# Threshold rounds, page shares and one transpose moved between the slots of a fused attention stage

## The chip, the cores and the metric

The kernel runs on one core of a Trainium2 chip. Its time is the device time in microseconds (us) of one execution; the kernel before took 3802.69, 3808.67 and 3809.89 us in three runs, a median of 3808.67 us. In the text PE is TensorE (its matrix unit; every f32 matmul of the program stands as two records in the trace), PEld its weight load, DVE is VectorE, ACT is ScalarE, POOL is GpSimd, and SP is the engine whose queue issues most of the transfers.

## The reference, cut to what matters

One layer with two groups of heads: group A does differential attention, group B picks 256 keys for each query by an indexer's score and attends only to them. A prompt of 1024 tokens and eight sample tokens over paged caches of 4096 tokens go through it.

```python
z = rmsnorm(x, pre_w) @ w_in                       # split into qa, ka, va, ga, qs, ks, vs, gs, qi, ki, wi
# group A, 8 heads: two softmaxes, their difference times the values
pr = softmax(s1) - lam * softmax(s2)
oa = rmsnorm(pr @ va, sub_w) * (1 - lam_init) * silu(ga)
# group B: indexer score, then the 256 best keys of each query
score = einsum('bqhs,bqh->bqs', relu(einsum('bqhd,bsd->bqhs', qi, ki)), wi)
score = where(k_pos <= q_pos, score, -inf)
_, idx = top_k(score, topk)
ob = softmax(qs . ks[idx]) @ vs[idx] * silu(gs)
x = x + rmsnorm(concat(oa, ob) @ w_out, post_w)
x = x + sigmoid(x @ w_pg + b_pg) * (p @ w_pe)
```

The 256th largest score of each query is found by bisection on the bits of the float: 31 rounds, each of which counts how many scores lie above a trial threshold.

## The kernel before, in words

The change lies in one stage of the program, from about 265 to 1752 us of the span. It works through nine slots, 0 to 8. In slot s the core projects the columns of head s of group A (in slot 8 those of group B's keys and values), does the prompt's attention of head s-1, scores the cached key pages of sample token s (slots 0 to 7), and sums the value pages of token s-1. Each slot has eight steps t = 0 to 7, one for each tile of 128 prompt tokens. Each engine has its own order, written out by hand; semaphores join them. There is no scheduler.

PE, in a step of slots 1 to 8: the score matmuls of tile t into PSUM tiles S[0] and S[1] (`scores`, L1291, L1294), two projection chunks of 16 matmuls each (`half`, L1258; chunk c is called twice, for its first and second eight), the transposes of the probabilities into TB (`probabilities`, L1302), the product with the values (`output`, L1311) and some value pages (`values`, L1330). The chunks and `output` share two PSUM tiles, Z[0] and Z[1]: before PE may start chunk c it waits until ACT has copied out what stood in that tile. Chunk 5 (the second one of t = 2) and chunk 6 (the first one of t = 3) both go to Z[1]. In slots 2 to 8 PE transposes the finished output of the head before in two halves, `stage(s, 0)` and `stage(s, 1)` (L1319), on either side of the second half of chunk 5. In slot 0 there are no attention steps: between its 16 chunks PE forms the indexer's scores (L1271), and inside chunk 15 it transposes queries and keys of head 0 (`turn(0)`, L1281) into S[0] and S[1].

ACT: `take` copies a chunk out of Z (L844, L846), `exps` does the softmax's exponentials (L887), `stage` copies a transposed half out of TB (L916) and issues the store to oT_d after the second (L919), `counts(s, r)` does one round of counting (L873, six ACTIVATEs of 384 to 1024 columns, each followed by the read of its accumulator), and `turned` copies S[0] and S[1] to qkT (L855), which frees both.

DVE: `page` multiplies a key page by the query (L973, unless POOL does it, for pages with p % 8 in 2, 5, 7: L805) and reduces the page before it (L977, L980); PAGES says how many pages stand in which step. `update` takes a round's counts, settles one bit and makes the next threshold (L1041 to L1043, L1022, L1023). `first_threshold` (L1029 to L1035 and the first trial) needs all indexer scores. `maxima` and `combine` serve the softmax, `natural` (L1113) the product with the values. After the last round `settle` (L1058 to L1073) and one `select(t)` for each t from 2 to 7 (L1079 to L1086) turn the thresholds into the mask.

ROUNDS_IN sets how many of the 31 rounds each slot does: the k-th round of a slot is counted by ACT in step k-1 and taken by DVE in step k. Where a count precedes a take in ACT's order, the take waits for it.

Of the kernel before, what the change touches and what calls it, by code (L numbers as in the profile page):

```python
# [20 lines left out]
NT = T // P  # L21
# [4 lines left out]
HA, HB, HKV = 8, 8, 2  # L26
# [57 lines left out]
def hymba_step(nc, x_prompt, x_sample, p_prompt, p_sample, cache_dk, cache_dv, cache_sk, cache_sv, cache_ik,  # L84
# [16 lines left out]
    with ctx:  # L101
# [469 lines left out]

        SLOTS = HA + 1
        POOL_PAGES = tuple(p for p in range(NPG) if p % 8 in (2, 5, 7))
        PAGES = {0: (3, 5, 5, 5, 4, 4, 3, 3)}
        PAGES.update({s: (0, 5, 5, 6, 4, 4, 5, 3) for s in range(1, HA)})
        VALUES = ((0, 0, 0), (0, 0, 4), (2, 0, 3), (2, 0, 3), (0, 2, 3), (0, 2, 3), (0, 2, 3), (0, 2, 1))
        ROUNDS_IN = (0,) + (4,) * (HA - 1) + (3,)
        FIRST_ROUND = [sum(ROUNDS_IN[:s]) for s in range(SLOTS + 1)]
        assert FIRST_ROUND[SLOTS] == 31
        PAIRS = [(t, q) for t in range(2, NT) for q in range(2)]  # L580
# [83 lines left out]
        with nc.Block() as block:  # L664
# [165 lines left out]
            def _(act):  # L830
# [17 lines left out]
                def turned(s):  # L848

                    if s == HA:  # L850
                        act.wait_ge(d_sel, 1)
                    for j in range(2):
                        act.wait_ge(s_full[j], SN[s, "qk"])
                        dst = qkT[:, j, :] if s < HA else kTb[:, j * T:(j + 1) * T]
                        act.activation(dst, S[j][:, :], ACT.Copy).then_inc(s_free[j], 1)  # L855

                def relu(t, q):

                    for j in range(2):
                        act.wait_ge(s_full[j], SN[0, t, q])  # L860
                        act.activation(S[j][:, 0:(t + 1) * P], S[j][:, 0:(t + 1) * P], ACT.Relu).then_inc(a_rl[j], 1)
# [46 lines left out]
                def roots(s):  # L908

                    act.activation(ss8, ss8, ACT.Sqrt, scale=1.0 / HD, bias=eps).then_inc(a_sq, 1)  # L910
# [8 lines left out]
                        act.dma_start(oT_d[h, :, :], flat(v_of(h))).then_inc(st_o, 16)  # L919

                for c in range(2 * NT):
                    if c == 2 * NT - 1:
                        turned(0)
                    take(0, c)
                    if c < len(PAIRS):
                        relu(*PAIRS[c])
                for s in range(1, SLOTS):
                    for t in range(NT):
                        if t:
                            take(s, 2 * t - 1)  # L930
                            if t == 3 and s > 1:
                                stage(s, 1)
                            square(s, t - 1)
                        elif s > 1:
                            square(s - 1, NT - 1)
                        exps(s, t)
                        if t == 0:
                            if s > 1:
                                roots(s - 1)
                            for c in (14, 15):  # L940
                                b, n = ZP[s - 1, c]
                                act.wait_ge(z_free[b], n)
                            act.activation(sig, g_of(s - 1).rearrange("p (a t) d -> p a t d", a=2), ACT.Sigmoid).then_inc(a_eg, 1)
                        if t == 1:
                            act.wait_ge(d_sub, s)
                            act.activation(ex[:, :, :], ex[:, :, :], ACT.Exp, scale=SC_A).then_inc(a_e, 1)
                        take(s, 2 * t)
                        for f in range(parts(t)):
                            probabilities(s, t, f)
                        if t == 2 and s > 1:  # L950
                            stage(s, 0)
                        if t < ROUNDS_IN[s]:
                            counts(s, t)
                    turned(s)
                    take(s, 2 * NT - 1)
# [7 lines left out]
            def _(dve):  # L963
# [217 lines left out]
                for t in range(NT):  # L1181
                    for c in (2 * t, 2 * t + 1):
                        if c < len(PAIRS):
                            index_score(*PAIRS[c])
                        if c == len(PAIRS):
                            first_threshold()
                        half = PAGES[0][t] // 2 if c % 2 == 0 else PAGES[0][t] - PAGES[0][t] // 2
                        pages(0, at, at + half)
                        at += half
                        if c == 9:  # L1190
                            rotate(0)
                for s in range(1, SLOTS):
                    at = 0
                    for t in range(NT):
                        if t:
                            natural(s, t - 1)
                        elif s > 1:
                            natural(s - 1, NT - 1)
                        maxima(s, t)
                        if t == 0:  # L1200
                            if s > 1:
                                sample_products(s - 1)
                            largest(s)
                        first = min(1, PAGES[s][t]) if s < HA else 0
                        if first:
                            pages(s, at, at + first)
                            at += first
                        combine(s, t)
                        if t == 1:
                            sums(s)  # L1210
                        if t == 0:
                            if s > 1:
                                sample_columns(s - 1)
                                finish(s - 1)
                            diagonal(s)
                            gate(s)
                            shift(s)
                        if 1 <= t <= ROUNDS_IN[s]:
                            update(FIRST_ROUND[s] + t - 1)
                        if t == 1:  # L1220
                            more = min(2, PAGES[s][t] - first) if s < HA else 0
                            if more:
                                pages(s, at, at + more)
                                at += more
                                first += more
                            factors(s)
                        if s == HA:
                            if t == 3:
                                settle()
                                select(2)  # L1230
                            if t >= 3:
                                select(t)
                            if t == NT - 1:
                                dve.nop().then_inc(d_sel, 1)
                        elif PAGES[s][t]:
                            pages(s, at, at + PAGES[s][t] - first)
                            at += PAGES[s][t] - first
                        if t == 4:
                            rotate(s)
# [1188 lines left out]
```

## Time and profile before

| what | value |
|---|---|
| time, median of three runs | 3808.67 us (3802.69 to 3809.89) |
| time of the profiled execution | 3802.69 us |
| its span | 3801.1 us |
| PE busy | 3404.8 us, 90% of the span |
| DVE busy | 1520.5 us, 40% |
| ACT busy | 818.8 us, 22% |
| POOL busy | 645.9 us, 17% |
| granted PE clock, mean | 0.946 of full |

The span is the time from the first to the last instruction of the core; 1.6 us of the profiled execution lie outside it. PE is busy through almost the whole span: what counts is where it waits, and what it waits for. The granted clock is 1.0 at full rate and 0.5 at half.

### The profile page before, as it was taken

To read this page: it belongs to the slowest core of one execution; us is meant where nothing else is said; L and a number is where in the kernel's file an instruction comes from. 1 tells how busy PE (TensorE), PEld (TensorE's weight loads), DVE (VectorE), ACT (ScalarE), POOL (GpSimd) and SP (SyncE) were. 2 spreads that over 40 slices of the span, in tenths; PEclk is the share of its full clock that TensorE was granted. 3 is DMA by queue.
4 is the path that set the end of the run, shared out by engine and by line. 5 is a ranking of instruction groups with operands and counts; after the bars stand their busy time and mean duration, and the time that the engine had idled before them with its cause. 6 is when DMAs were issued, how large, how long until landed. Compare 5 with 4: busy or idle time off the path is not lost. (4 is left out here: it accounts for less than half of the span.)

```text
span 3801.1 us, 46411 instructions
## 1 busy us (share of the span) xinstructions
PE 3404.8 (90%) x17025; PEld 2314.7 (61%) x17025; DVE 1520.5 (40%) x2771; ACT 818.8 (22%) x1798; POOL 645.9 (17%) x736
## 2 busy tenths in 40 slices
PE   5869899999999999994395999999889999899999
PEld 3657777777777777773234777777744444444443
DVE  2028877777767777655561111111200002311111
ACT  4012324243332424321001222222300001100000
POOL 0005444443535444200003000000000000000000
PEclk9989999999999999997595999999999999999999
DMA  9775576776868677542002111110301111211110
GB/s 347 244 217 159 195 279 213 248 268 223 284 216 284 213 245 267 190 139 79 0 1 80 37 29 28 28 28 6 133 33 45 44 56 42 97 64 47 48 59 22
DMA packets 315389, 497.45 MB, mean 131 GB/s; under 512 B 26145, under 2 KB 211770, under 8 KB 314002
## 3 DMA queue, kind: packets, MB, share of 16 engines
q1 hardware_dynamic: 301520, 473.26, 37.7%
q0 software_dynamic: 9728, 12.60, 1.1%
q10 hardware_dynamic: 3922, 8.65, 0.6%
q8 instruction: 139, 2.28, 0.2%
q14 instruction: 80, 0.66, 0.1%
HBM read 466.55 MB, written 27.90 MB: 130 GB/s over the span
## 5 line engine op out<-in xcount | busy, mean ns | idle before, releaser
L1258 PE MATMUL Z<-W,hT 128*128 128x256 f32 x4608 | 1041.8, 384 | 15.2 <-DMA W<-in_w_in_dram 13.6
L1258 PEld LDWEIGHTS Z<-W,hT 128*128 128x128 f32 x4608 | 871.0, 192 | 136.1 <-DMA W<-in_w_in_dram 14.0
L2152 PE MATMUL S<-W,hT 128*128 128x512 f32 x1408 | 646.8, 598 | 8.4 <-DMA hT<-oT_d 8.4
L2152 PEld LDWEIGHTS S<-W,hT 128*128 128x128 f32 x1408 | 265.0, 191 | 356.2 <-issue 346.8
L977 DVE TENSOR_REDUCE sc<-big 128x16 f32<-128x1024 f32 x256 | 309.6, 1209 | 0.4 <-DVE isc L1014 0.3
L2152 PE MATMUL Z<-W,hT 128*128 128x512 f32 x640 | 304.6, 594 | 0.0
L811 POOL TENSOR_TENSOR kprod<-kib,qib 128x256 f32<-128x256 f32 x256 | 221.9, 871 | 382.2 <-DVE srel L980 354.2
L805 POOL TENSOR_TENSOR big<-big,qb 128x1024 f32<-128x1024 f32 x96 | 231.3, 2410 | 170.7 <-DMA big<-in_cache_diff_k_dram 170.6
L973 DVE TENSOR_TENSOR big<-big,qb 128x1024 f32<-128x1024 f32 x160 | 211.9, 1324 | 60.5 <-DMA big<-in_cache_diff_k_dram 58.2
L2152 PEld LDWEIGHTS Z<-W,hT 128*128 128x128 f32 x640 | 122.1, 191 | 154.1 <-issue 153.7
L1813 PE MATMUL Z<-W,hT 128*128 128x256 f32 x896 | 209.8, 395 | 0.0
L1813 PE MATMUL DB<-W,hT 128*128 128x256 f32 x896 | 198.8, 380 | 0.0
L1330 PE MATMUL DB<-big,ex 128*4 128x256 f32 (+1 forms) x2112 | 142.4, 383 | 60.5 <-DMA big<-in_cache_diff_v_dram 60.2
L1813 PEld LDWEIGHTS Z<-W,hT 128*128 128x128 f32 x896 | 176.4, 200 | 25.2
L1813 PEld LDWEIGHTS DB<-W,hT 128*128 128x128 f32 x896 | 168.1, 190 | 21.7
L1983 DVE SCALAR_TENSOR_TENSOR vg<-Z,small,vg 128x128 f32<-128x128 f32 x64 | 22.4, 351 | 359.2 <-PE Z L1865 359.0
L873 ACT ACTIVATE vg<-isc,small 128x384 bf16<-128x384 f32 (+1 forms) x186 | 163.9, 881 | 5.8 <-DVE small L1023 0.8
L794 POOL DMA_DIRECT2D kib<-in_cache_idx_k_dram x256 | 139.9, 547 | 147.8 <-issue 141.6
L1093 DVE TENSOR_REDUCE small<-S 128x1 f32<-128x256 f32 (+7 forms) x128 | 90.9, 752 | 150.8 <-PE S L1294 150.8
L887 ACT ACTIVATE e<-S,small 128x256 f32<-128x256 f32 (+7 forms) x128 | 93.6, 736 | 227.8 <-issue 214.0
L1330 PEld LDWEIGHTS DB<-big,ex 128*4 128x4 f32 (+1 forms) x2112 | 40.9, 85 | 125.0 <-DMA big<-in_cache_diff_v_dram 79.5
L1835 PE MATMUL S<-big,qkT 128*128 (+3 forms) x288 | 91.9, 416 | 19.9 <-ACT qkT L1901 19.9
(540 smaller groups left out, 3375.5 us busy)
## 6 DMA issues: line engine op xcount, KB each, us to landing
big<-in_cache_diff_k_dram SPq DMA_DIRECT2D x256, 512.0 KB, 6.2
big<-in_cache_diff_v_dram SPq DMA_DIRECT2D x256, 512.0 KB, 5.5
W<-in_w_in_dram SPq DMA_DIRECT2D x27, 2048.0 KB, 9.9
W<-in_w_in_dram SPq DMA_DIRECT2D x52, 1024.0 KB, 7.4
W<-in_w_ple_gate_dram SPq DMA_DIRECT2D x16, 1024.0 KB, 5.1
W<-in_w_out_dram SPq DMA_DIRECT2D x12, 1024.0 KB, 5.1
kib<-in_cache_idx_k_dram POOLq DMA_DIRECT2D x256, 32.0 KB, 3.7
hT<-oT_d SPq DMA_DIRECT2D x3, 2048.0 KB, 21.7
```

The source lines that it names most:

```text
L794: pool.dma_start(kib[:, j % 2, q, :], ci[ds(ids[q], 1), :, :].rearrange("o p d -> (o p) d")).then_inc(i_rdy[j % 2], 16)
L805: pool.tensor_tensor(ring_k[u % 4], ring_k[u % 4], qb[:, :], ALU.mult).then_inc(k_mul[u % 4], 1)
L811: pool.tensor_tensor(kprod[:, u % 2, :, :], kib[:, j % 2, :, :], spread(qib[:, h, :], 1, 4), ALU.mult).then_inc(q_rdy[u % 2], 1)
L873: act.activation(junkb(s, r)[:, 0:w], score(t), ACT.Sign, scale=-1.0, bias=thrf[:, t:t + 1], accum_out=ssum[:, t:t + 1]).then_inc(a_cnt, 1)
L887: act.activation(e12[:, j, 0:n], S[j][:, 0:n], ACT.Exp, scale=SC_A, bias=nmx[:, t, j:j + 1], accum_out=rsum[:, t, j:j + 1]).then_inc(s_fre ...
L973: dve.tensor_tensor(ring_k[p % 4], ring_k[p % 4], qb[:, :], ALU.mult).then_inc(k_mul[p % 4], 1)
L977: dve.tensor_reduce(sc[:, u, :], ring_k[u % 4].rearrange("p (g d) -> p g d", d=64), AX.X, ALU.add).then_inc(k_used[u % 4], 1)
L1258: mm = pe.matmul(Z[b][:, 0:CW], hT[:, k, t * P:(t + 1) * P], W[:, w, k, :], start=(k == 0), stop=(k == KT - 1))
L1330: mm = pe.matmul(DB[32 * g:32 * g + 4, 0:256], ex[0:r, v, 4 * g:4 * g + 4], ring_v[v % 3][0:r, 256 * g:256 * g + 256], start=(v == 0), sto ...
L1813: mm = pe.matmul(PB[t % 2][:, 0:CW], hT[:, k, t * P:(t + 1) * P], W[:, u, k, :], start=(k == 0), stop=(k == KT - 1))
L1835: pe.matmul(S[j][:, lo:hi], qkT[:, u, t * P:n], kTb[:, ds((m // 2) * T + lo, hi - lo)], start=True, stop=t < 2 and not own)
L2152: mm = pe.matmul(b, hT[:, k, t * P:(t + 1) * P], Wr[:, k, :], start=(k == 0), stop=(k == KT - 1))
```

## The change

Four edits, all inside the stage with the nine slots:

- Two of the 31 rounds move from slot 8 to slot 0: slot 0 has two, slots 1 to 7 four as before, slot 8 one. ACT counts them behind `take(0, 14)` and `take(0, 15)`; DVE takes both after all of slot 0's pages.
- ACT's `turned(0)` moves from ahead of `take(0, 15)` to behind the last count of slot 0.
- In slots 2 to 8 ACT copies both transposed halves in step t = 2, ahead of that step's count; before, the second half stood behind `take(s, 5)` in step t = 3.
- Slot 0's pages are spread differently over its steps (32 in all, as before), and `settle` and the selects of slot 8 start at t = 1, with one select in each step from t = 2, instead of `settle` and two selects in t = 3.

```diff
-        PAGES = {0: (3, 5, 5, 5, 4, 4, 3, 3)}
+        PAGES = {0: (3, 4, 4, 4, 4, 4, 4, 5)}
...
-        ROUNDS_IN = (0,) + (4,) * (HA - 1) + (3,)
+        ROUNDS_IN = (2,) + (4,) * (HA - 1) + (1,)
...
                 for c in range(2 * NT):
-                    if c == 2 * NT - 1:
-                        turned(0)
                     take(0, c)
                     if c < len(PAIRS):
                         relu(*PAIRS[c])
+                    if c >= 2 * NT - ROUNDS_IN[0]:
+                        counts(0, c - 2 * NT + ROUNDS_IN[0])
+                turned(0)
...
                             take(s, 2 * t - 1)
-                            if t == 3 and s > 1:
-                                stage(s, 1)
                             square(s, t - 1)
...
                         if t == 2 and s > 1:
-                            stage(s, 0)
+                            for f in range(2):
+                                stage(s, f)
                         if t < ROUNDS_IN[s]:
                             counts(s, t)
...
+                for r in range(ROUNDS_IN[0]):
+                    update(r)
                 for s in range(1, SLOTS):
...
                         if s == HA:
-                            if t == 3:
+                            if t == 1:
                                 settle()
-                                select(2)
-                            if t >= 3:
+                            if t >= 2:
                                 select(t)
```

The first place is ACT between slots 0 and 1 (Z is a projection chunk, isc the indexer's scores, S the turned queries and keys). Here are the end of the second new count and what follows it; ahead of these rows stand the first count, the copy of chunk 15 and the rest of the second:

```order
+L873 ACTIVATE vg,small<-isc,small 128x768
+L873 ACTIVATE vg,small<-isc,small 128x896
+L873 ACTIVATE vg,small<-isc,small 128x1024
 L855 ACTIVATE qkT<-S 128x1024 x2
-L846 ACTIVATE vg<-Z 128x2x128
 L887 ACT_TABLE_LOAD
```

The two copies of L855 now come behind two counts and the copy of chunk 15.

On DVE at the end of slot 0 (the pages' reduction ends, slot 1's maxima begin) stand the two updates, the first of which waits for the first count and the second for the second:

```order
 L980 TENSOR_REDUCE srel<-kprod 128x4
+L1041 TENSOR_TENSOR small<-small 128x8
+L1042 TENSOR_SCALAR small<-small 128x8
+L1043 TENSOR_TENSOR small<-small 128x8
+L1022 TENSOR_SCALAR small<-small 128x8
+L1023 TENSOR_TENSOR small<-small 128x8
```

The updates stand behind every page of slot 0 and ahead of slot 1's first instruction.

The third place is ACT in step t = 2 of slots 2 to 7 (L916 copies a transposed half, L873 is the count, L844 the copy of chunk 5 that frees Z[1]). Before:

```order
L916 ACTIVATE vg<-TB 128x512
L873 ACTIVATE vg,small<-isc,small 128x384
L873 ACTIVATE vg,small<-isc,small 128x512
L873 ACTIVATE vg,small<-isc,small 128x640
L873 ACTIVATE vg,small<-isc,small 128x768
L873 ACTIVATE vg,small<-isc,small 128x896
L873 ACTIVATE vg,small<-isc,small 128x1024
L844 ACTIVATE qk<-Z 128x256
L916 ACTIVATE vg<-TB 128x512
L919 DMA oT_d<-vg 128x1024
L905 ACTIVATE sqj,small<-Z,small 128x128
```

And in the changed kernel:

```order
L916 ACTIVATE vg<-TB 128x512 x2
L919 DMA oT_d<-vg 128x1024
L873 ACTIVATE vg,small<-isc,small 128x384
L873 ACTIVATE vg,small<-isc,small 128x512
L873 ACTIVATE vg,small<-isc,small 128x640
L873 ACTIVATE vg,small<-isc,small 128x768
L873 ACTIVATE vg,small<-isc,small 128x896
L873 ACTIVATE vg,small<-isc,small 128x1024
L844 ACTIVATE qk<-Z 128x256
L905 ACTIVATE sqj,small<-Z,small 128x128
```

The second copy of L916, and with it the store, moved from behind to ahead of the count. PE's order is the same in both kernels.

## Rows read from the trace of the kernel before

**Rows 1.** The page, part 1: busy us, share of the span, instructions
```profile
PE 3404.8 (90%) x17025; PEld 2314.7 (61%) x17025; DVE 1520.5 (40%) x2771; ACT 818.8 (22%) x1798; POOL 645.9 (17%) x736
```

**Rows 2.** Waits of PE, 300 to 1500 us: total us, times, longest us
```profile
PE DB L1330 <- DMA big<-in_cache_diff_v_dram: 52.5, 27, 5.0
```

**Rows 3.** Timeline of PE, slots 0 to 1: start, us, instruction [idle before it]
```profile
405.76 3.62 PE L1258 MATMUL Z<-W,hT 128*128 128x256 f32 x16
409.31 0.49 PE L1291 MATMUL S<-qkT 64*128 64x128 f32 x4
...
421.98 0.38 PE L1364 MATMUL DB<-ident,small 128*16 128x128 f32 x1 [4.89 <-DVE small L1152]
```

**Rows 4.** Timeline of DVE and POOL, end of slot 0 and one update of slot 1
```profile
399.34 0.17 DVE L1023 TENSOR_TENSOR small<-small 128x8 int32<-128x8 int32 x1
...
409.22 6.67 DVE L973 TENSOR_TENSOR big<-big,qb 128x1024 f32<-128x1024 f32 x1
...
420.18 0.47 DVE L1093 TENSOR_REDUCE small<-S 128x1 f32<-128x128 f32 x2
...
440.59 0.16 DVE L1041 TENSOR_TENSOR small<-small 128x8 f32<-128x8 f32 x1
...
441.39 0.17 DVE L1023 TENSOR_TENSOR small<-small 128x8 int32<-128x8 int32 x1
...
408.80 2.35 POOL L805 TENSOR_TENSOR big<-big,qb 128x1024 f32<-128x1024 f32 x1
```

**Rows 5.** Groups of DVE by form, 300 to 420 us: busy us, mean ns
```profile
L977 DVE TENSOR_REDUCE sc<-big 128x16 f32<-128x1024 f32 x30 | 36.4, 1212 | 0.4 <-DVE isc L1014 0.3
L973 DVE TENSOR_TENSOR big<-big,qb 128x1024 f32<-128x1024 f32 x18 | 31.6, 1755 | 0.8 <-DVE isc L1014 0.7
L980 DVE TENSOR_REDUCE srel<-kprod 128x4 f32<-128x256 f32 x30 | 12.3, 411 | 1.5 <-POOL kprod L811 1.5
```

**Rows 6.** Timeline of ACT, end of slot 0
```profile
400.76 0.38 ACT L846 ACTIVATE vg<-Z 128x256 f32<-128x256 f32 x1 [7.26 <-PE Z L1258]
405.09 1.94 ACT L855 ACTIVATE qkT<-S 128x1024 f32<-128x1024 f32 x2 [3.94 <-PE S L1281]
```

**Rows 7.** Timeline of ACT, slot 7, steps 2 and 3
```profile
1469.07 0.60 ACT L916 ACTIVATE vg<-TB 128x512 f32<-128x512 f32 x1 [3.40 <-PE TB L1319]
1469.57 0.60 ACT L873 ACTIVATE vg<-isc,small 128x384 bf16<-128x384 f32 x1
...
1475.47 0.36 ACT L844 ACTIVATE qk<-Z 128x256 f32<-128x256 f32 x1
1475.73 0.58 ACT L916 ACTIVATE vg<-TB 128x512 f32<-128x512 f32 x1
...
1476.73 0.37 ACT L905 ACTIVATE sqj<-Z,small 128x128 bf16<-128x128 f32 x1 [0.42 <-ACT vg L916]
```

**Rows 8.** Timeline of PE, slot 7, steps 2 and 3
```profile
1468.43 0.60 PE L1319 MATMUL TB<-ident,vg 128*128 128x128 f32 x4
...
1472.33 0.60 PE L1319 MATMUL TB<-ident,vg 128*128 128x128 f32 x4
...
1476.00 0.29 PE L1294 MATMUL S<-causal,identb 128*128 128x128 bf16 x2
1476.13 7.12 PE L1258 MATMUL Z<-W,hT 128*128 128x256 f32 x32
```

**Rows 9.** Timeline of PE, fourth value page of slots 1 and 7, and what follows
```profile
454.49 1.04 PE L1330 MATMUL DB<-big,ex 128*4 128x256 f32 x8 [5.03 <-DMA big<-in_cache_diff_v_dram]
...
465.75 1.05 PE L1330 MATMUL DB<-big,ex 128*4 128x256 f32 x16
...
1455.04 0.61 PE L1330 MATMUL DB<-big,ex 128*4 128x256 f32 x8 [3.04 <-DMA big<-in_cache_diff_v_dram]
...
1463.62 1.05 PE L1330 MATMUL DB<-big,ex 128*4 128x256 f32 x16
```

**Rows 10.** Timeline of PE, slot 8, step 4
```profile
1669.22 3.72 PE L1258 MATMUL Z<-W,hT 128*128 128x256 f32 x16 [1.09 <-ACT sqj L905]
1673.58 0.66 PE L1302 MATMUL TB<-ident,e 128*128 128x128 f32 x4 [0.64 <-DVE e L1105]
```

**Rows 11.** Busy time by window: PE, PEld, DVE, ACT, POOL, PEclk, DMA share, GB/s
```profile
452.00:464.00 12.00, 9.51 (x43) 7.25 (x44) 9.49 (x15) 1.69 (x6) 6.05 (x4) 0.72 0.92 351
1455.00:1464.00 9.00, 8.96 (x58) 7.09 (x62) 7.02 (x15) 1.51 (x5) 4.23 (x4) 1.00 0.95 365
```

## The prediction

> **What bounds the kernel now.** I read the page's busy shares first: PE is busy for 90% of the span, DVE for 40%, ACT for 22% [rows 1]. A low share of ACT does not say that moving its work is free; it says that only its order can hurt. Next I read PE's waits in the stage of the nine slots. Apart from one wait at the seam of slots 0 and 1, nearly all of PE's idle time there is for value pages, 52.5 us in 27 waits between 300 and 1500 us [rows 2]. No other engine holds PE up in slots 2 to 7 by more than fractions of a microsecond. So the change can win little there, and what it can lose depends on how late ACT now frees a tile that PE needs. For that I read the timelines of ACT and PE side by side at the two places where ACT's order changes: the seam of slots 0 and 1 [rows 3, 4, 6] and step 2 of a middle slot [rows 7, 8].
>
> **The seam of slots 0 and 1.** Before, PE finishes slot 0's last chunk half, issued at 405.76, and goes on with slot 1's scores at 409.31, since `turned(0)` had emptied S[0] and S[1] from 405.09 on, for 1.94 us [rows 3, 6]. Only at 421.98 does PE do the transpose of the sample's maxima, after 4.89 us of waiting for DVE, which closes slot 0's pages at 420.18 [rows 3, 4]. PE was thus ready for that transpose at 421.98 - 4.89 = 417.1, 7.8 us after the scores began.
>
> Now `turned(0)` stands behind both counts, and the second count needs the threshold that `update(0)` makes, which stands behind all of slot 0's pages on DVE. That is a chain PE has no way around, because its next instructions are the scores into S.
>
> - First count: chunk 14 is copied at 400.76 [rows 6] and the first threshold is ready at 399.5 [rows 4]. One count takes from 1469.57 to 1475.47, 5.9 us [rows 7]. It ends by 407.1 and is hidden, since DVE is busy with pages for much longer.
> - DVE's pages: before, six pages and the closing reduction stood behind the first threshold; now nine. The first threshold cannot move forward by three pages, since it needs the last indexer scores; only one multiply of about 1.2 us is gone ahead of it, because one of the two pages between is now POOL's. The three extra pages are three reductions of 1.212 us, three of 0.411 us and two multiplies at the mean of 1.755 us, 8.4 us together [rows 5]. DVE ends its pages at 420.2 + 8.4 - 1.2 = 427.4.
> - `update(0)`: its five small steps span 440.59 to 441.39 plus 0.17, 1.0 us [rows 4]: 428.4. Second count, 5.9 us: 434.3. `turned(0)`, 1.94 us and some 0.1 us to get to PE: scores start at 436.4, where they stood at 409.31. PE stands idle for about 27 us.
> - The transpose of the maxima is due 7.8 us after the scores, 444.2. DVE's maxima and the sample's maximum need 2 us behind the scores and are not late any more, so the old wait of 4.89 us does not come on top; it is the same time, counted in the difference 444.2 - 421.98 = 22.2 us.
>
> Part of it comes back. The transfers of slot 1 start some 7 us later but PE's need for them 22 us later, so the wait of 5.03 us for the fourth value page should shrink to the 3.04 us of slot 7, and with it part of the slow stretch behind it: -2.0 and -1.2 us [rows 9]. PE then resumes at its low clock after a long idle stretch; the nearest row says that up to 2.7 us are lost after a wait (below), but the old 4.89 us wait already paid for a part of this: +0.5 us. Seam together: 22.2 - 2.0 - 1.2 + 0.5 = +19.5 us. Bounds: if none of the three pages meets the kind of stretched multiply that took 6.67 us at 409.22 [rows 4], and that one does not recur, DVE is 7 us earlier and the seam costs about 12; with one more such multiply and the full slow stretch it costs about 27.
>
> What that stretched multiply is: it began 0.4 us after a POOL multiply of 2.35 us on the same tile [rows 4]. The Trainium skill, "SBUF — State Buffer", section "Who interferes with whom", states that a DVE instruction with two SBUF inputs contends with a GpSimd instruction that reads SBUF, and that whoever comes second blocks. By this rule each of the two further DVE multiplies among the pages behind the threshold is a further chance of such a block, while the reductions are free of it; I have it in the sum only through the mean of 1.755 us, and one whole block more would make the total 5.4 us longer. The rule speaks against spreading pages into this tail.
>
> **Step 2 of slots 2 to 7.** Before, ACT copies the first transposed half at 1469.07, starts the count at 1469.57, and copies chunk 5 at 1475.47, done at 1475.83 [rows 7]. PE starts chunk 6, which needs the same tile, at 1476.13, directly behind its score matmuls [rows 8]. The cover is only about 0.2 us: the count ends just in time. Now ACT must wait for the second transposed half. PE transposes it at 1472.33 [rows 8]; the copy follows a transpose by 0.64 us, as 1468.43 to 1469.07 shows, so 1472.97. From the start of the second copy to the next ACTIVATE, with the store's issue between, it is 1475.73 to 1476.73, 1.0 us [rows 7]. The count starts at 1473.97 instead of 1469.57, 4.4 us late, and so does the copy of chunk 5. Less the 0.2 us of cover, PE waits 4.2 us ahead of chunk 6. All else in steps 3 to 7 hangs on PE's chunks, so ACT and DVE shift along and give nothing back. The step looks alike in each of these six slots: 6 x 4.2 = +25.2 us. Slot 8 has no count in step 2 any more, so nothing is late there; slot 1 has no such transpose.
>
> Could the waits for value pages absorb it? They follow PE's own release of a three-page ring, so they move with PE. At most the DVE pages that gate SP's queue catch up; I take nothing for it and keep 1 us a slot as a bound.
>
> A wait of PE also costs clock. After 5.03 us of waiting the granted clock fell to 0.72 over 452 to 464 us, and the work from 454.49 to 465.75 took 11.26 us; after 3.04 us the clock stayed at 1.00 and the same work took 8.58 us, from 1455.04 to 1463.62 [rows 9, 11]. The price lies between 0 and 2.7 us; on a straight line, 4.2 us of waiting cost 1.6 us. 6 x 1.6 = +9.6 us, bounds 0 and 16.
>
> **Slot 8.** `settle` and two selects in one step hold `natural` up, for which PE waits 1.09 and 0.64 us [rows 10]. Spread out, they fit under PE's chunks: -1.7 us. The last select ends where it did, so the stage's end does not move otherwise. The two counts that leave slot 8 were hidden and give nothing. Rounds in slots 1 to 7 are as many as before, and the store issued earlier is awaited by nobody who is late.
>
> **Sum.** 19.5 + 25.2 + 9.6 - 1.7 = +52.6 us on the profiled execution of 3802.69 us (span 3801.1 us and 1.6 us around it): 3855.3 us. That execution is the fastest of three, 6.0 us under the median of 3808.67 us; I add half of that distance and forecast 3858 us.
>
> **Rivals.** (1) ACT's wait does not reach PE: the stall in step 3 lets value pages land and PE's later waits shrink by as much. For it: 52.5 us of such waits are there to be eaten. Against it: the ring has three pages, and its releases are PE's own. Then only the seam stays: 3802.7 + 19.5 - 1.7 = 3820 to 3826 us. (2) Both places cost their upper bounds: a further blocked multiply at the seam and the full slow stretch after each wait, 27 + 25.2 + 16 - 1.7 = +66 us, about 3872 us. (3) Faster: the selection of slot 8 is what counts, and the pages spread later in slot 0 cost nothing. For it, the two waits of slot 8 are real; the price is -1.7 us and at most twice that with the slow clock behind them, 3799 to 3805 us. It decides only if the second count is over before 407 us, and DVE would have to make its threshold ahead of its pages; it is written behind them. (4) No change: the seam's and slot 8's shifts cancel, which needs a seam below 2 us.
>
> **Chances.** Forecast 0.80, rival (1) 0.07, (2) 0.08, (3) 0.03, (4) 0.02. A measurement of this kernel can tell about 0.2% (7.6 us) from no change. Faster 0.03, same 0.03, slower 0.94. Low end: seam 12, waits 6 x 3.2, no slow stretch, slot 8 twice 1.7: +28, 3830 us. High end: +66, from the slowest of the runs: 3876; rounded outward, 3828 to 3880 us.
>
> **What would show it.** At the seam: ACT's L855 copies near 434 us, and one PE idle of about 27 us before the first L1291 of slot 1, put down to ACT qkT. In slots 2 to 7: a PE wait of about 4.2 us before L1258, released by ACT's copy of qk, six times, and the two L916 copies 3.9 us apart with the count behind. In slot 8: no wait for sqj. The forecast is wrong if the six waits are missing, if they come with equally fewer waits for value pages, or if `turned(0)` comes before 425 us.

## The result and the profile after

The changed kernel takes 3867.53 us, median of four runs (3865.37 to 3871.03), beside 3809.09 us for the kernel before in the same set: 1.0158 times as long, interval 1.0141 to 1.0176. A second set gave 1.0148 (1.0127 to 1.0168). The forecast of 3858 us missed the median by 9.5 us; 3867.5 lies inside the range of 3828 to 3880, and nearer to the 3872 us of rival (2) than to the forecast.

The changed kernel's profiled execution took 3868.42 us, with a span of 3866.8 us: 65.7 us more than the span before. The numbers of lines behind the edits rise by one: L1258 of before is L1259 now, L1291 is L1292. The page, part 1, answers to [rows 1]:

```profile
PE 3425.2 (89%) x16995; PEld 2328.5 (60%) x17025; DVE 1517.2 (39%) x2771; ACT 819.8 (21%) x1798; POOL 644.7 (17%) x736
```

PE has the same work but is 20.4 us longer busy. That is not more matmuls (30 fewer were recorded), it is the same ones at a lower clock: the mean granted clock fell from 0.946 to 0.937. The rest of the 65.7 us are waits. Three of the largest groups of PE's waits in the changed kernel, those that the stage of the nine slots can change (total us, times, longest):

```profile
PE DB L1331 <- DMA big<-in_cache_diff_v_dram: 60.5, 32, 3.6
...
PE S L1292 <- ACT qkT L855: 25.7, 1, 25.7
PE Z L1259 <- ACT qk L844: 23.6, 6, 4.1
```

The second and the third are new. The waits for value pages are as many and as long as before, 60.5 us against 60.2 us in 32 waits over the whole program: the new waits were not absorbed by them.

**The seam of slots 0 and 1.** The timeline of PE, which answers to [rows 3] (start, us, instruction, idle before it):

```profile
406.04 3.62 PE L1259 MATMUL Z<-W,hT 128*128 128x256 f32 x16
435.39 0.80 PE L1292 MATMUL S<-qkT 64*128 64x128 f32 x4 [25.73 <-ACT qkT L855]
436.12 0.40 PE L1295 MATMUL S<-causal,identb 128*128 128x128 bf16 x2
436.31 8.91 PE L1259 MATMUL Z<-W,hT 128*128 128x256 f32 x32
445.06 0.27 PE L1365 MATMUL DB<-ident,small 128*16 128x128 f32 x1
```

The scores of slot 1 start 26 us later than before, and the two chunk halves behind them took 8.91 us instead of some 7.1, at the lower clock. DVE's timeline there, which answers to [rows 4]:

```profile
398.43 0.17 DVE L1023 TENSOR_TENSOR small<-small 128x8 int32<-128x8 int32 x1
...
415.48 6.66 DVE L973 TENSOR_TENSOR big<-big,qb 128x1024 f32<-128x1024 f32 x1
...
426.42 0.15 DVE L1041 TENSOR_TENSOR small<-small 128x8 f32<-128x8 f32 x1
...
415.06 2.34 POOL L805 TENSOR_TENSOR big<-big,qb 128x1024 f32<-128x1024 f32 x1
...
418.72 2.33 POOL L805 TENSOR_TENSOR big<-big,qb 128x1024 f32<-128x1024 f32 x1
```

The first threshold is 0.9 us earlier, and one multiply is stretched to 6.66 us again, behind a POOL multiply that began at 415.06. Then ACT's timeline, which answers to [rows 6]:

```profile
409.70 0.38 ACT L846 ACTIVATE vg<-Z 128x256 f32<-128x256 f32 x1 [2.37 <-PE Z L1259]
427.42 0.61 ACT L873 ACTIVATE vg<-isc,small 128x384 bf16<-128x384 f32 x1 [17.34 <-DVE small L1023]
...
433.33 1.92 ACT L855 ACTIVATE qkT<-S 128x1024 f32<-128x1024 f32 x2
```

ACT sits for 17.34 us in front of the second count; `turned(0)` is queued behind it, and PE behind that. Only 5.9 us of the 25.7 us are the count itself.

**Step 2 of slots 2 to 7.** ACT and PE in slot 3, which answer to [rows 7, 8]:

```profile
830.01 0.60 ACT L916 ACTIVATE vg<-TB 128x512 f32<-128x512 f32 x1 [3.29 <-PE TB L1320]
830.64 0.35 ACTq L919 DMA_DIRECT2D oT_d<-vg  x1
831.04 0.61 ACT L873 ACTIVATE vg<-isc,small 128x384 bf16<-128x384 f32 x1 [0.43 <-ACT vg L916]
...
836.96 0.36 ACT L844 ACTIVATE qk<-Z 128x256 f32<-128x256 f32 x1
```

```profile
833.05 0.29 PE L1295 MATMUL S<-causal,identb 128*128 128x128 bf16 x2
837.37 9.79 PE L1259 MATMUL Z<-W,hT 128*128 128x256 f32 x32 [4.03 <-ACT qk L844]
847.09 1.05 PE L1331 MATMUL DB<-big,ex 128*4 128x256 f32 x16
```

The copy of chunk 5 ends at 837.32 and PE starts chunk 6 at 837.37. The chunk then takes 9.79 us, where 7.12 us stood before [rows 8]; the mean granted clock over it is 0.73, and 1.00 over the 7.12 us. In the six slots the chunk behind this wait took 8.86, 9.79, 9.85, 9.69, 9.79 and 9.76 us: 15.0 us over six times 7.12.

**Slots 2 to 7 as a whole**, from the transposes at the end of slot 1 to those at the end of slot 7: time, busy us of PE, PEld, DVE, ACT, POOL, granted clock, share of the transfers, GB/s. Before, then after:

```profile
578.70:1574.30 995.60, 946.13 (x6068) 750.86 (x6067) 732.55 (x1117) 356.28 (x804) 449.76 (x494) 0.99 0.73 248
```

```profile
592.90:1643.20 1050.30, 974.99 (x6069) 768.16 (x6067) 735.57 (x1117) 357.23 (x804) 448.23 (x494) 0.96 0.69 235
```

The six slots grew by 54.7 us; PE is busy 28.9 us longer with 6068 and 6069 recorded matmuls, and waits 25.8 us longer. So in this pair of traces more than half of the growth is the clock, whose mean fell from 0.99 to 0.96 of full. Outside them, the stretch from slot 0's transposes to slot 1's (404.0 to 578.7 before, 404.3 to 592.9 after) grew by 13.9 us, and slot 8 got 1.9 us shorter (163.2 to 161.3).

### The profile page after: what moved, and what is told of

Its sections match the earlier page's. It is cut to its first block and busy times, and to the rows that moved or that the text cites. A ratio compares the mean times of both kernels' runs of the same rounds, so it can differ in the third digit from the quotient of the medians.

```text
span 3866.8 us, 46383 instructions
## 1 busy us (share of the span) xinstructions
PE 3425.2 (89%) x16995; PEld 2328.5 (60%) x17025; DVE 1517.2 (39%) x2771; ACT 819.8 (21%) x1798; POOL 644.7 (17%) x736
## 5 line engine op out<-in xcount | busy, mean ns | idle before, releaser
L1259 PE MATMUL Z<-W,hT 128*128 128x256 f32 x4608 | 1061.0, 389 | 37.7 <-ACT qk L844 23.6
L1259 PEld LDWEIGHTS Z<-W,hT 128*128 128x128 f32 x4608 | 884.4, 195 | 165.0 <-ACT qk L844 26.0
L2153 PEld LDWEIGHTS Z<-W,hT 128*128 128x128 f32 x640 | 121.5, 190 | 153.0 <-issue 152.6
L1814 PE MATMUL Z<-W,hT 128*128 128x256 f32 x896 | 210.2, 395 | 0.3 <-issue 0.3
L1331 PE MATMUL DB<-big,ex 128*4 128x256 f32 (+1 forms) x2112 | 143.3, 385 | 60.7 <-DMA big<-in_cache_diff_v_dram 60.5
L1814 PEld LDWEIGHTS Z<-W,hT 128*128 128x128 f32 x896 | 176.6, 200 | 25.7 <-issue 0.5
L873 ACT ACTIVATE vg<-isc,small 128x384 bf16<-128x384 f32 (+1 forms) x186 | 164.0, 881 | 24.9 <-DVE small L1023 17.3
L1292 PE MATMUL S<-qkT 64*128 64x128 f32 (+3 forms) x576 | 91.7, 446 | 28.1 <-ACT qkT L855 25.7
```

The costliest lines, as they stand in the source:

```text
L873: act.activation(junkb(s, r)[:, 0:w], score(t), ACT.Sign, scale=-1.0, bias=thrf[:, t:t + 1], accum_out=ssum[:, t:t + 1]).then_inc(a_cnt, 1)
L1259: mm = pe.matmul(Z[b][:, 0:CW], hT[:, k, t * P:(t + 1) * P], W[:, w, k, :], start=(k == 0), stop=(k == KT - 1))
L1292: pe.matmul(S[j][:, lo:hi], qkT[64 * j:64 * j + 64, 0, t * P:n], qkT[64 * j:64 * j + 64, 1, lo:hi], start=True, stop=(hi < n))
L1331: mm = pe.matmul(DB[32 * g:32 * g + 4, 0:256], ex[0:r, v, 4 * g:4 * g + 4], ring_v[v % 3][0:r, 256 * g:256 * g + 256], start=(v == 0), sto ...
L1814: mm = pe.matmul(PB[t % 2][:, 0:CW], hT[:, k, t * P:(t + 1) * P], W[:, u, k, :], start=(k == 0), stop=(k == KT - 1))
L2153: mm = pe.matmul(b, hT[:, k, t * P:(t + 1) * P], Wr[:, k, :], start=(k == 0), stop=(k == KT - 1))
```

## The experiments

The two theories at the start: (A) two orders on ACT cost all of it, the one at the seam and the one in step 2, each with the slow clock that follows its wait; (B) the seam shifts the slots against the transfers, and part of the growth of slots 2 to 7 comes from that shift. The sets of runs were taken on several chips; ratios are to the kernel before on the same chip, with their 95% intervals; 0.001 is 3.8 us.

**1. The changed kernel without the move of the second half**

```diff
                             take(s, 2 * t - 1)
+                            if t == 3 and s > 1:
+                                stage(s, 1)
                             square(s, t - 1)
...
                         if t == 2 and s > 1:
-                            for f in range(2):
-                                stage(s, f)
+                            stage(s, 0)
```

> The changed kernel with the copy of the second transposed half (and its store) back behind the copy of chunk 5, in step 3; the rounds, pages, turned(0) and settle stay moved. Theory A (the copy of chunk 5 comes late because the count now stands behind the second transposed half, and this one wait with the slow clock that follows it is all of the 54.7 us that slots 2 to 7 grew by): the six waits of PE before chunk 6 are gone, slots 2 to 7 are back at some 995 us together, the time is 3867 - 55 = about 3812 us, 3810 to 3822. Rival B (part of the growth, in particular the slow stretches at the value pages of steps 1, 5 and 6, comes from the seam having shifted the slots against the transfers): the six waits go, but 10 to 25 us stay, 3825 to 3840 us.

Measured: 1.0046 (1.0029 to 1.0063), 17.5 us over before; median 3824.75 us. The six waits are gone, PE's groups in slots 2 to 7 are back to the value pages:

```profile
PE DB L1332 <- DMA big<-in_cache_diff_v_dram: 49.5, 25, 3.4
PE S L1293 <- PE DB L1332: 2.0, 6, 0.3
```

and the windows of slots 2 to 7 say:

```profile
595.90:1602.70 1006.80, 955.23 (x6069) 756.86 (x6067) 722.29 (x1116) 356.82 (x804) 450.35 (x494) 0.98 0.72 246
```

Against this kernel the changed one spends 43.5 us more in slots 2 to 7: 23.7 us of waiting, which are the six waits of 23.6 us, and 975.0 - 955.2 = 19.8 us of longer busy time. The ratios say the same: 1.0158 - 1.0046 is 42.7 us, and 38.9 us with the second set. The edit is worth some 41 us, not the 55 that the first pair of traces showed. The time, 3825, lies at the edge of what rival B gave, 3 us above theory A's range, so this experiment alone does not decide between the two.

**2. The move of the second half alone**, applied to the kernel before: the diff of experiment 1 turned around.

> The kernel before with one edit: both transposed halves are copied in step 2, ahead of the count, in slots 2 to 8. Here slot 8 keeps its count in step 2. Theory A: six waits of 3.9 us, and a seventh in slot 8, each with a slow stretch; 9 us a slot, 3809 + 55 + 9 = about 3872 us, 3860 to 3876. Rival B: only the wait and the stretch right behind it, 3.9 + 2.7 us a slot, 3809 + 46 = 3855 us or less.

Measured: 1.0116 (1.0099 to 1.0133), 44.2 us. PE waits for chunk 5's copy in all seven slots, 4.0 us each. With no shift at the seam at all, the edit costs 6.3 us a slot here, and 41 / 6 = 6.8 us a slot in the changed kernel. Theory A's expectation was 20 us too high, as it took 9 us a slot from one pair of traces, and the time fell inside what rival B had given (3855 us or less). What decides against B are the lengths of slots 2 to 7 in the traces. With the early copy they took 1050.3, 1045.4 and 1045.9 us in the three traces with a late seam (the changed kernel twice, and experiment 4) and 1044.1 us here, without one. Without the early copy they took 1006.8, 999.9 and 997.6 us behind a late seam (experiments 1, 3 and 8) and 995.6, 1003.4 and 1015.2 us without (the kernel before and the two traces of experiment 9). The seam moves neither group by more than traces of one kernel differ among themselves.

```profile
575.90:1620.00 1044.10, 969.77 (x6069) 766.04 (x6068) 728.13 (x1117) 357.06 (x804) 447.07 (x494) 0.96 0.69 237
```

Here too PE's busy time in slots 2 to 7 is long, 969.8 us, at a mean clock of 0.96.

**3. The changed kernel with step 2's count behind the copy of chunk 5**

```diff
-                        if t < ROUNDS_IN[s]:
+                        if t < ROUNDS_IN[s] and not (t == 2 and s > 1):
                             counts(s, t)
...
                             take(s, 2 * t - 1)
+                            if t == 3 and s > 1 and ROUNDS_IN[s] > 2:
+                                counts(s, 2)
                             square(s, t - 1)
```

> The changed kernel, with the count of step 2 put behind the copy of chunk 5 in slots 2 to 7; both halves are still copied early and the store still goes early. Theory A: what costs is only that chunk 5's copy is late, so the six waits vanish and the time is that of e1_no_stage_move within 5 us, near 3812 us. Rival D (the early second copy or the early store is what costs, through TB or the transfers): the time stays above 3850 us. A third outcome, the exponentials of step 3 now late by 6 us behind the count, would show as a wait of PE for the probabilities of step 3 of 0 to 2 us a slot, 3812 to 3830 us.

Measured: 1.0046 (1.0032 to 1.0060), median 3823.45 us, the same as experiment 1. Both halves are still copied early and the store still goes early; only the copy of chunk 5 is in time again. Rival D falls: the early copy and the early store cost nothing that can be measured. PE's waits over slots 2 to 7:

```profile
PE DB L1333 <- DMA big<-in_cache_diff_v_dram: 47.5, 24, 3.5
PE S L1294 <- PE DB L1333: 2.0, 6, 0.3
PE TB L1305 <- DVE e L1107: 0.2, 1, 0.2
```

The late exponentials of step 3, which I had feared, cost PE nothing: the one wait of 0.2 us for the probabilities has a match of 0.3 us in the kernel before.

**4. The changed kernel with turned(0) in its old place**

```diff
                 for c in range(2 * NT):
+                    if c == 2 * NT - 1:
+                        turned(0)
                     take(0, c)
...
-                turned(0)
```

> The changed kernel with turned(0) back in its old place ahead of the copy of chunk 15; both counts of slot 0 stay. PE can then run slot 1's scores and its first two chunks at once, as before. Theory A for the seam (PE's wait of 25.7 us is the chain pages, update, count, turned): the wait of 25.7 us is gone, but DVE reaches slot 1's maxima only behind its second update, at 434.5 us; the transpose of the maxima is then at about 436.5 instead of 445.1, so the seam gets 8 to 9 us shorter and the time is 3867 - 9 = 3858 us. Rival (the place of turned(0) is all that costs at the seam): it gets back to 422 us, 22 us shorter, 3845 us.

Measured: 1.0143 (1.0126 to 1.0160), median 3861.59 us; by the ratios that is 6 us below the first set of the changed kernel and 2 us below the second. The intervals overlap, so the time alone does not tell them apart. The trace does:

```profile
405.86 1.91 PE L1283 MATMUL S<-ident,qk 128*128 128x128 f32 x16
...
411.79 7.14 PE L1260 MATMUL Z<-W,hT 128*128 128x256 f32 x32
437.51 0.38 PE L1366 MATMUL DB<-ident,small 128*16 128x128 f32 x1 [18.57 <-DVE small L1153]
```

The chunk halves run early, as before the change, and PE then waits 18.57 us for DVE's maxima, which stand behind the second update. From the transposes of slot 0 (405.86 here, 404.29 in the changed kernel) to the maxima's transpose are 31.7 us instead of 40.8. The place of `turned(0)` is worth 9.1 us there. What remains over the 18.0 us of the kernel before is 13.7 us: the later end of the pages, the two updates and the second count, which PE now reaches through DVE's update and not through ACT.

**5. A shorter wait in step 3.** In the changed kernel each ACTIVATE of step 2's count reads only 128 columns (`w` is the width that it reads). This leaves out part of the counting of six rounds.

```diff
-                        w = (t + 1) * P
+                        w = P if s > 1 and r == 2 else (t + 1) * P
```

> The changed kernel with a shorter count in step 2 of slots 2 to 7: each of its six ACTIVATEs reads 128 columns instead of 384 to 1024, which leaves out part of the counting of those six rounds. By the trace (0.61 us for 384, 1.15 us for 1024 columns) the count gets 2.9 us shorter, so PE's wait ahead of chunk 6 falls from 4.0 to 1.1 us. The question is what the slow clock behind that wait costs. Theory A (the wait has to be some 3 us or longer for the clock to fall): with the wait the slow stretches of step 3 vanish too, some 19 us in all; 3867 - 17 - 19 = about 3831 us, and no stretch at half clock begins in step 3. Rival (any added wait costs clock, also a short one): the stretches of step 3 stay, 3850 us.

Measured: 1.0052 (1.0032 to 1.0073), median 3829.28 us. PE's six waits are 1.14 to 1.18 us, and the chunk behind them is at full clock in all six slots, as in slot 3:

```profile
832.49 7.17 PE L1259 MATMUL Z<-W,hT 128*128 128x256 f32 x32 [1.14 <-ACT qk L844]
```

6.9 us of waits are left, and the time is 2.3 us above experiment 1, which is less than the intervals can tell. The chunk behind a wait of 1.1 us lost no clock in any of the six.

**6. The same with half of each tile's columns**, which leaves out half of the counting of those rounds.

```diff
-                        w = (t + 1) * P
+                        w = (t + 1) * P // 2 if s > 1 and r == 2 else (t + 1) * P
```

> The changed kernel with the count of step 2 of slots 2 to 7 reading half of each tile's columns, which leaves out half of the counting of those six rounds. By the two durations of the trace (0.61 us for 384, 1.15 us for 1024 columns) it is 1.8 us shorter, so PE waits 2.2 us ahead of chunk 6, between the 4.0 us of the changed kernel and the 1.1 us of e5_narrow_count. Theory A (a wait of some 3 us is needed): like e5 no stretch at half clock begins in step 3, and the time is e5's plus at most 6 x 1.1 = 6.5 us, 3829 to 3836 us. Rival (the slow stretch comes in proportion to the wait): about half of the changed kernel's 43 us over e1_no_stage_move, 3845 us.

Measured: 1.0087 (1.0064 to 1.0111), by the ratios 15.6 us over experiment 1. The four runs lie far apart, 3832.95 to 3851.96 us with a median of 3848.91, so the time alone excludes neither expectation. In the trace, six waits of 2.22 to 2.27 us are 13.5 us of it. The chunk behind them was slow in four of the six slots (8.70 to 8.86 us in 3, 4, 6 and 7) and not in two (7.17 us in 2 and 5):

```profile
664.11 7.17 PE L1259 MATMUL Z<-W,hT 128*128 128x256 f32 x32 [2.22 <-ACT qk L844]
...
834.16 8.70 PE L1259 MATMUL Z<-W,hT 128*128 128x256 f32 x32 [2.27 <-ACT qk L844]
```

The windows over these two chunks give the granted clock, 1.00 and 0.82 (it stands third from the end):

```profile
664.11:671.20 7.09, 7.09 (x32) 5.99 (x32) 5.98 (x14) 1.74 (x6) 3.37 (x7) 1.00 0.89 348
834.16:842.80 8.64, 8.64 (x35) 7.09 (x37) 7.17 (x15) 1.74 (x6) 3.00 (x6) 0.82 0.74 284
```

Theory A's number fell: a wait of some 3 us is not needed, 2.26 us often do. Nor is the price in proportion to the wait, as the rival had it: for waits of equal length it was 0 or about 1.6 us. Behind the longer waits it was never 0: in the 26 waits of 3.5 to 4.1 us of five traces (the changed kernel twice, experiments 2, 4 and 7) the chunk took 1.7 to 2.7 us more each time.

**7. The move of the second half in slot 4 alone**, in the kernel before (`if s == 4` ahead of the second `stage`).

> The kernel before with both halves copied early in slot 4 alone. Theory A (each slot pays for itself): one wait of 4.0 us and one slow stretch in slot 4, 3809 + 6 to 8 us = 3815 us, and the other slots as before within their spread. Rival B (one shift of PE against the transfers changes the slow stretches of all later slots): slots 5 to 8 grow by 2 us or more each, 3822 us or more.

Measured: 1.0005 (0.9991 to 1.0019), from -3.4 to +7.2 us. One slot's price of 6 to 7 us cannot be told from none by this. The trace has the one wait, 4.01 us in slot 4. Rival B's 13 us or more lie outside the interval, so a single shift of PE in slot 4 does not slow the slots behind it by 2 us each.

**8. Experiment 1 with slot 0's pages spread as before**

```diff
-        PAGES = {0: (3, 4, 4, 4, 4, 4, 4, 5)}
+        PAGES = {0: (3, 5, 5, 5, 4, 4, 3, 3)}
```

> As e1_no_stage_move, with slot 0's pages spread as before, 3,5,5,5,4,4,3,3. Three pages fewer stand behind the first threshold and ahead of update(0). Theory A for the seam: the second count starts some 6 us earlier (421 instead of 427 us), PE's wait is 20 instead of 25.9 us, the time 3825 - 6 = 3819 us. Rival (POOL or the transfers, not the place of the pages, set the end of slot 0's pages): the seam stays within 2 us of e1.

Measured: 1.0032 (1.0020 to 1.0045), 12.2 us over before and 5.3 us below experiment 1; the intervals overlap. PE's wait at the seam is 19.60 instead of 25.93 us. ACT's timeline:

```profile
421.53 0.61 ACT L873 ACTIVATE vg<-isc,small 128x384 bf16<-128x384 f32 x1 [11.21 <-DVE small L1024]
427.44 1.92 ACT L855 ACTIVATE qkT<-S 128x1024 f32<-128x1024 f32 x2
```

The second count starts 6.0 us earlier than in experiment 1 (427.55), as theory A had it. By the trace the new spreading of the pages is a cost by itself: it moves three pages into the stretch where the seam's chain begins. The times agree with that and do not show it alone.

**9. A version meant to beat both.** Experiment 8 with `turned(0)` in its old place and `update(0)` in the middle of the last pages:

```diff
+                        if c == 2 * NT - 2:
+                            update(0)
-                for r in range(ROUNDS_IN[0]):
-                    update(r)
+                update(1)
```

> A version that may beat both: the kernel before with the rounds moved as in the change (two in slot 0, one in slot 8) and settle and selects spread, but turned(0) in its old place, slot 0's pages as before, the second halves as before, and update(0) taken by DVE in the middle of the last pages, so that the second count ends under them. Theory A: the seam costs only two updates on DVE, 2 us, and slot 8 gives 2 to 4 us back: the time is that of the kernel before, 3803 to 3811 us, and PE's wait for the maxima at the seam is 5 to 8 us. Rival (moving the rounds costs by itself): 3815 us or more.

Measured: 0.9989 (0.9976 to 1.0003), median 3805.33 us beside 3808.63. PE waits 7.51 us for the maxima at the seam (4.89 before):

```profile
426.51 0.38 PE L1368 MATMUL DB<-ident,small 128*16 128x128 f32 x1 [7.51 <-DVE small L1154]
```

> The version e7_update_early once more, in more rounds, since its ratio to the kernel before was 0.9989 with an interval from 0.9976 to 1.0003. If the 2 us that slot 8 gives back and the 2.6 us more of waiting at the seam are all, the ratio is 1.000 within 0.001; if it is really faster, below 0.999 with an interval that ends under 1.

Measured again, in more rounds: 0.9992 (0.9982 to 1.0002). Both intervals reach past 1: this version cannot be told from the kernel before. It has the rounds of the change and, as far as can be measured, none of its cost. Moving rounds into slot 0 is harmless by itself; the orders of ACT and DVE around them are not. It differs from experiment 8 in two places at once, `turned(0)` and `update(0)`, and the share of each is not shown.

**10. The changed kernel once more**

> The changed kernel once more beside e9_half_count on one chip: its slots 2 to 7 grew by 54.7 us in the first trace, but the median against e1_no_stage_move says 43 us for the same edit. Theory A (the number of slow stretches behind the waits differs by a few from execution to execution): the time is 3860 to 3868 us and the sum of slots 2 to 7 differs from the first trace by up to 10 us, while the six waits are 4.0 us again.

Measured: 1.0148 (1.0127 to 1.0168). Its six waits are 4.0 us each again; slots 2 to 7 took 1045.4 us (595.9 to 1641.3) instead of 1050.3.

## Why the prediction was right, and where it was not

- **The seam's chain** was right to a microsecond or two. Forecast: DVE through its pages at 427.4, measured 426.4; scores at 436.4, measured 435.4; the transpose of the maxima at 444.2, measured 445.1, since the chunk behind the long wait ran slow. Experiments 4 and 8 showed that `turned(0)` and the pages each lie on this chain: 9.1 us by the trace for the one, and for the other 6.3 us of PE's wait by the trace and 5.3 us by the time.
- **What comes back behind the seam** was sized too small: net 2.7 - 0.5 = 2.2 us in the forecast. From the transpose of the maxima to the transposes at the end of slot 1 went 156.8 us in the kernel before and 147.8 in the changed one, 9.0 us less. The kernel before was itself slow there: experiments 2 and 7, with its seam, took 153.2 and 153.7 us, and six traces with the changed seam 147.4 to 150.4 us. On average 5.8 us came back. The wait for the fourth value page fell from 5.03 to 3.56 us, not to 3.04.
- **The pages' term** was 1.2 us too large: forecast 8.4 us, measured 7.2, as DVE's stretch from the first threshold to the end of the pages went from 20.7 to 27.8 us. It put the two extra multiplies at 1.755 us each, a mean that holds the stretched one, and they took 1.22 us each; against that, DVE waited 2.04 us for POOL's product ahead of the stretched multiply, 0.55 us more than before, which is not in the sum. No second multiply was stretched. The one stretched multiply came again, 6.66 us, 0.42 us behind the start of a POOL multiply. The Trainium skill, "SBUF — State Buffer", section "Who interferes with whom", states that a DVE instruction with two SBUF inputs contends with a GpSimd instruction that reads SBUF, and that the one which comes second blocks. The trace agrees that DVE's multiply, the second to come, was held up. But POOL's multiply ended at 417.40 and DVE's at 422.14, 1.1 us behind the end of POOL's next multiply, so here the hold outlasted the instruction that it began with.
- **The wait in step 3** was right: forecast six of 4.2 us, 25.2 us; measured 23.6 us, 4.0 us in five slots and 3.5 us in slot 4. Experiment 3 shows that the copy of chunk 5 is what it hangs on.
- **The slow clock behind these waits** is the term that was mis-sized: forecast 6 x 1.6 = 9.6 us, measured 19.8 us of longer busy time against experiment 1, above the bound of 16 us that I gave. I drew a straight line between two rows, one wait of 3.04 us without loss and one of 5.03 us with 2.7 us. There is no such line, and the 3.04 us row was an exception [rows 9, 11]. The trace of the kernel before has nine waits for value pages of 2.9 to 3.2 us in slots 2 to 8, and seven of them were followed by a slow stretch. Behind the six new waits, of 3.5 to 4.1 us, every chunk was slow, for 15.0 us together. The other 4.8 us stand elsewhere in the slots. In slot 3, at step 6, the third value page came after a wait of 2.55 us and the scores behind it took 2.98 us, where the kernel before waited 1.92 us and took 1.78 us. Why those stretches were more frequent beside the moved copy, and whether they always are, stays open: experiment 9 had some as well, without the edit.
- **Slot 8** gave 1.9 us in the trace, forecast 1.7. PE's waits for `square` and for the probabilities are gone. Only this part of the change points the way it was meant to.
- **Rival (1)**, that waits for value pages absorb the new waits, is out: 47.0 us of them in slots 2 to 7 before, 49.0 us after. **Rival (2)** was nearer in its total, 3872 us, and not in its seam: it had 27 us there and a second blocked multiply, which did not come. Its 16 us for the clock were nearer than my 9.6, and still too few.

Of the nine waits, one with a slow stretch behind it, in slot 6, and one without, in slot 3 (the same eight matmuls take 1.04 us at the low level of the clock and 0.61 at the high one):

```profile
1289.64 1.04 PE L1330 MATMUL DB<-big,ex 128*4 128x256 f32 x8 [2.90 <-DMA big<-in_cache_diff_v_dram]
```

```profile
789.14 0.61 PE L1330 MATMUL DB<-big,ex 128*4 128x256 f32 x8 [2.97 <-DMA big<-in_cache_diff_v_dram]
```

The terms side by side, measured as differences between the means of all traces that have a part of the change and of those that do not (us):

| term | forecast | measured |
|---|---|---|
| seam, to the end of slot 1 | 19.5 | 17.4 (six traces with it, three without) |
| waits, slots 2 to 7 | 25.2 | 24.6 (four with, six without) |
| clock, slots 2 to 7 | 9.6 | 18.7 (the same ten) |
| slot 8 | -1.7 | -2.1 (eight with, two without) |
| sum | 52.6 | 58.6 |

The measured sum matches the 58.4 us between the medians, and experiment 1, which has just the seam and slot 8, measured 17.5 us (11 to 24) where these two terms give 15.3. So the clock term was 9.1 us too small, and the other three were together 3.1 us too high; that these cancel in part is luck. The remaining 3.5 us of the 9.5 come from the starting point: the traced execution of the kernel before is 6.4 us below its median in this set, and I added only 3 us. It has few slow stretches in slots 2 to 7: 946.1 us busy, where the five other traces with the same work there have 949.1 to 961.4.

## What to carry to other kernels

On an in-order engine with little to do, look for the instruction that just makes it: here ACT was 21% busy, and the copy that PE needed was only some 0.2 us early, so a wait of 3.3 us, a copy and a store's issue put ahead of a count became 4.0 us of PE idle in each of six slots. Before moving work ahead of a release, check what the work itself waits for, since everything queued behind it inherits that wait. And price a wait of PE with its clock: behind 4 us of idle time the next chunk cost 1.7 to 2.7 us more, behind 1.1 us nothing. Read that price from all waits of a length that the trace holds, not from one row: the trace of before had nine waits of some 3 us, and the one that I took for the forecast was one of the two that cost nothing.

## What the runs showed of the hardware that I had not expected

- A wait of 2.26 us ahead of chunk 6 was followed by a chunk at partly half clock in four of six slots of one execution, and by one at full clock in the other two. The same matmuls took 8.70 to 8.86 us or 7.17 us; there was no value between.
- Behind the 25.7 us wait at the seam the scores and the two chunk halves took 2.1 us more than before (8.91 instead of 7.14 us for the halves): a wait six times as long did not cost more clock than one of 4.0 us.
- Two traces of one kernel can differ by 9 us in PE's busy time over some 1000 us, by the clock alone: the two of experiment 9 have 952.5 and 961.4 us in slots 2 to 7. A single pair of traces overstated the edit of experiment 1 by some 13 us; the medians and a third kernel set it right.
